# Three of the four gate tiles and the output projection of a hybrid decoder step, computed with seven half products instead of eight

## What was changed

The gate tiles mb1 to mb3 and all four tiles of `w_out` go through `seven_products`, each with 28 calls of a 128 x 128 weight on 272 tokens in place of 32. mb0 stays as it was, with mb0's second half written after `out_norm(2)` and `(3)`. Seven sums of weights per layer are added on GpSimd. The sums of the normed activations (`gsum`) are formed on GpSimd, the last one in place once gb1 is done; those of the mixed rows (`msum`) on VectorE, after every second row of `mix`. The gate partials are copied by ScalarE and added by VectorE before the sigmoid; those of the output projection are added into `xT` by VectorE. The first product of `w_out` starts on single rows of `mix`, where all eight were awaited before. pb4 to pb7 use the other pool of banks. GpSimd's load of the convolution state stands after the first five weight sums, and its wait for the feed-forward activation sums is gone.

```diff
-SEVENS = [f"{kind}{i}" for i in range(1, FFN // WCOLS) for kind in "ug"] + [f"d{n}" for n in range(len(DOWN))]
+COPIED = [f"mb{i}" for i in range(1, 4)] + [f"{kind}{i}" for i in range(1, FFN // WCOLS) for kind in "ug"]
+ADDED = [f"wo{i}" for i in range(4)] + [f"d{n}" for n in range(len(DOWN))]
+SEVENS = COPIED[0:3] + ADDED[0:4] + COPIED[3:] + ADDED[4:]
 SEVEN_AT = {name: n for n, name in enumerate(SEVENS)}
+COPIED_AT = {name: n for n, name in enumerate(COPIED)}
+ADDED_AT = {name: n for n, name in enumerate(ADDED)}
...
-        sums = [kv_kT[:, 1536 * i:1536 * i + 1536].rearrange("p (s k n) -> p s k n", s=3, k=4) for i in range(2)]
+        rows4 = qT[:, :, :].rearrange("p r n -> p (r n)")
+        sums = [v.rearrange("p (s k n) -> p s k n", s=3, k=4) for v in (kv_kT[:, 2304:3840], rows4[:, 0:1536])]
         hsum = carve(TOFF + 2176, 4, 4, HALF)
-        strip = [kv_kT[:, 3072 + HALF * i:3072 + HALF * i + HALF] for i in range(6)]
-        strip += [qT[:, :, :].rearrange("p r n -> p (r n)")[:, HALF * i:HALF * i + HALF] for i in range(8)]
+        gsum = [carve(12224 + 1088 * i, 4, HALF) for i in range(2)] + [carve(8704, 4, HALF)]
+        mstrip = [carve(14400, HALF)] + [carve(9856 + HALF * i, HALF) for i in range(8)] + [carve(12224 + HALF * i, HALF) for i in range(3)]
+        msum = [mstrip[3 * j:3 * j + 3] for j in range(4)]
...
+                gp.wait_ge(*S.at(gp, "kd_ready", 1))
+                low, high = hT[:, 0:4, :], hT[:, 4:8, :]
+                gp.tensor_tensor(gsum[0], low[:, :, HALF:NT], low[:, :, 0:HALF], ALU.subtract).then_inc(*S.inc(gp, "g_sum"))
+                gp.wait_ge(*S.at(gp, "g_sum", 1))
+                gp.tensor_tensor(gsum[1], high[:, :, HALF:NT], gsum[0], ALU.subtract).then_inc(*S.inc(gp, "g_sum"))
+                gp.wait_ge(*S.at(gp, "g_sum", 2))
+                gp.tensor_tensor(gsum[2], high[:, :, 0:HALF], gsum[1], ALU.subtract).then_inc(*S.inc(gp, "g_sum"))
...
-                for name in SEVENS:
+                weight_sums("mb1")
+                gp.wait_ge(*S.filled(gp, "gb1"))
+                gp.tensor_tensor(low[:, :, HALF:NT], high[:, :, HALF:NT], low[:, :, HALF:NT], ALU.subtract).then_inc(*S.inc(gp, "g_sum"))
+                gp.wait_ge(*S.filled(gp, "pa7"))
+                for name in ("mb2", "mb3", "wo0", "wo1"):
+                    weight_sums(name)
+                gp.wait_ge(*S.at(gp, "state_stored"))
+                gp.wait_ge(*S.at(gp, "arena_ffn"))
+                gp.nop().then_inc(*S.inc(gp, "settled"))
+                gp.dma_start(cst[0:16, :], ins["state_conv"][one].rearrange("o b k f -> (o b k) f")).then_inc(*S.inc(gp, "conv_in", 16))
+                for name in SEVENS[5:]:
...
+            def gate_seven(i, pool):
+
+                n = COPIED_AT[f"mb{i}"]
+                ready = [S.at(pe, "g_sum", t) for t in (1, 2, 4, 3)]
+                taken = [S.at(pe, "copied", 3 * n + t + 1) for t in range(3)] + [S.at(pe, "met", n + 1)]
+                seven_products(f"mb{i}", pool, f"gb{2 * i}", f"gb{2 * i + 1}", 4, lambda k: hT[:, k, 0:HALF], lambda k: hT[:, 4 + k, 0:HALF], lambda k: hT[:, 4 + k, HALF:NT],
+                               (ready[0], lambda k: gsum[0][:, k, :]), (ready[1], lambda k: gsum[1][:, k, :]),
+                               (ready[2], lambda k: hT[:, k, HALF:NT]), (ready[3], lambda k: gsum[2][:, k, :]), taken)
+
+            def out_seven(i):
+
+                ready = [S.at(pe, "m_sum", 12 + t) for t in (1, 3, 2, 4)]
+                taken = [S.at(pe, "added", 4 * i + t + 1) for t in range(4)]
+                seven_products(f"wo{i}", "TS"[i % 2], f"wo{2 * i}", f"wo{2 * i + 1}", 4, lambda k: mix[:, 2 * k, 0:HALF], lambda k: mix[:, 2 * k + 1, 0:HALF], lambda k: mix[:, 2 * k + 1, HALF:NT],
+                               (ready[0], lambda k: msum[k][0]), (ready[1], lambda k: msum[k][1]),
+                               (ready[2], lambda k: mix[:, 2 * k, HALF:NT]), (ready[3], lambda k: msum[k][2]), taken,
+                               ready=None if i else lambda k: S.at(pe, "mix", 2 * k + 1))
...
                 out_norm(0)
                 out_norm(1)
+                sb_ = wload("mb0")
+                fm("S", "gb0", sb_, 0)
+                out_norm(2)
+                out_norm(3)
+                fm("S", "gb1", sb_, P)
                 for i in range(2):
-                    for mm_ in (2 * i, 2 * i + 1):
-                        sb_ = wload(f"mb{mm_}")
-                        for c in range(2):
-                            fm("S", f"gb{2 * mm_ + c}", sb_, P * c)
-                            if mm_ == 0 and c == 0:
-                                out_norm(2)
-                                out_norm(3)
+                    if i == 0:
+                        gate_seven(1, "S")
+                    else:
+                        gate_seven(2, "S")
+                        gate_seven(3, "T")
                     w = ring[:, wload(f"pb{i}"), :].rearrange("p (h n) -> p h n", n=512)
                     for c in range(4):
-                        product("T", f"pb{4 * i + c}", lambda k: w[:, k, P * c:P * c + P], lambda k: BT[:, k, :], GH,
+                        product("TS"[i], f"pb{4 * i + c}", lambda k: w[:, k, P * c:P * c + P], lambda k: BT[:, k, :], GH,
                                 ready=("bt_head", 0) if i == 0 and c == 0 else None)
-                pe.wait_ge(*S.at(pe, "mix", KC))
-                for mm_ in range(4):
-                    s = wload(f"wo{mm_}")
-                    w = ring[:, s, :].rearrange("p (k n) -> p k n", n=256)
-                    for c in range(2):
-                        product("T", f"wo{2 * mm_ + c}", lambda k: w[:, k, P * c:P * c + P], lambda k: mix[:, k, :], KC)
+                for i in range(4):
+                    out_seven(i)
...
-                for m in range(KC):
+                def take(name, i, ticket, out):
+
+                    act.wait_ge(*S.at(act, "part", 5 * SEVEN_AT[name] + i + 1))
+                    run(out, PS[:, S.banks(act, ticket), 0:HALF], ACT.Copy).then_inc(*S.inc(act, "copied"))
+
+                def take_last(ticket, out):
+
+                    act.wait_ge(*S.filled(act, ticket))
+                    run(out, PS[:, S.banks(act, ticket), 0:HALF], ACT.Copy).then_inc(*S.drain(act, ticket))
+
+                for m in range(2):
                     act.wait_ge(*S.filled(act, f"gb{m}"))
                     b = S.banks(act, f"gb{m}")
-                    if m >= 4:
-                        act.wait_ge(*S.at(act, "mix", m - 3))
-                    run(two(sB[m % 4]), pair2(b), ACT.Sigmoid).then_inc(*S.drain(act, f"gb{m}"))
+                    run(two(sB[m]), pair2(b), ACT.Sigmoid).then_inc(*S.drain(act, f"gb{m}"))
+                for i in range(1, 4):
+                    c, name = 2 * i, f"mb{i}"
+                    g0, g1 = sB[c % 4], sB[(c + 1) % 4]
+                    if i >= 2:
+                        act.wait_ge(*S.at(act, "mix", c - 2))
+                    take(name, 0, f"gb{c}", g0[:, 0:HALF])
+                    take(name, 1, f"gb{c + 1}", g1[:, HALF:NT])
+                    take(name, 2, f"gb{c}", g0[:, HALF:NT])
+                    act.wait_ge(*S.drained(act, f"gb{c + 1}"))
+                    run(g0, g0, ACT.Sigmoid).then_inc(*S.inc(act, "gate_b"))
+                    take_last(f"gb{c}", g1[:, 0:HALF])
+                    act.wait_ge(*S.drained(act, f"gb{c}"))
+                    act.wait_ge(*S.at(act, "met", COPIED_AT[name] + 1))
+                    run(g1, g1, ACT.Sigmoid).then_inc(*S.inc(act, "gate_b"))
...
-                    raw_and_square(k, f"wo{k}", PR_FFN, 0)
+                    raw_and_square(k, f"wo{k + 1 - 2 * (k % 2)}", PR_FFN, 0)
...
+                def add_seven(name, first, second, d0, d1):
+
+                    n, at = COPIED_AT[name], SEVEN_AT[name]
+                    z = S.banks(dv, second)
+                    dv.wait_ge(*S.at(dv, "part", 5 * at + 4))
+                    dv.wait_ge(*S.at(dv, "copied", 3 * n + 1))
+                    tt(d0[:, 0:HALF], PS[:, z + 1, 0:HALF], d0[:, 0:HALF], ALU.add).then_inc(*S.inc(dv, "dve_step"))
+                    dv.wait_ge(*S.at(dv, "part", 5 * at + 5))
+                    dv.wait_ge(*S.at(dv, "copied", 3 * n + 2))
+                    tt(d1[:, HALF:NT], PS[:, S.banks(dv, first), 0:HALF], d1[:, HALF:NT], ALU.add).then_inc(*S.inc(dv, "met"))
+                    dv.wait_ge(*S.filled(dv, second))
+                    dv.wait_ge(*S.at(dv, "copied", 3 * n + 3))
+                    tt(d0[:, HALF:NT], PS[:, z, 0:HALF], d0[:, HALF:NT], ALU.add).then_inc(*S.drain(dv, second))
+                def add_rows(name, first, second, pair, beside):
+
+                    at, n, bx, bz = SEVEN_AT[name], ADDED_AT[name], S.banks(dv, first), S.banks(dv, second)
+                    x0, x1 = xT[:, 2 * pair, :], xT[:, 2 * pair + 1, :]
+                    dv.wait_ge(*S.at(dv, "part", 5 * at + 1))
```

(160 more changed lines are left out.)

## The computation

```
P = rmsnorm(x) @ w_in                 # 1024 wide input; gA, gB are 1024 columns each of P
A = sparse attention(P);  B = gated linear attention(P)          # 512 wide each
mix = sigmoid(gA) * (A @ w_pa) + sigmoid(gB) * (B @ w_pb)
x += mix @ w_out                                                   # 1024 x 1024
h2 = rmsnorm(x);  u, g = split(h2 @ w_up)
x += (gelu(causal_conv3(u)) * g) @ w_down
```

## The kernel as it stood

| what | value |
| --- | --- |
| median of 3 runs | 2200.66 us (2198.23 to 2205.04) |
| the profiled execution's own time, and its span | 2216.76 us, 2214.9 us |
| TensorE (PE) busy | 2160.3 us, 98% of the span |
| share of PE in the chain that ended last | 90% |
| VectorE (DVE), ScalarE (ACT), GpSimd (POOL) busy | 48%, 23%, 22% |
| granted TensorE clock | 0.992 |

### One profiled run, no edit

The page is one execution under the profiler, slowest core; times in us unless marked ns, Lnnn a source line. Parts: engine busy times, 40 slices in busy tenths (PEclk is TensorE's granted clock), DMA queues, the critical chain, the costliest instruction groups (busy, mean ns, idle before and its releaser), DMA issues.

```text
span 2214.9 us, 30179 instructions
## 1 busy us (share of the span) xinstructions
PE 2160.3 (98%) x12119; PEld 1732.5 (78%) x12119; DVE 1065.3 (48%) x2228; ACT 501.3 (23%) x1076; POOL 495.9 (22%) x501
## 2 busy tenths in 40 slices
PE   8998999999999999999999989999999999999999
PEld 7787866778887888888877867767788878888887
DVE  5466646554115555543326666465441265555522
ACT  3124124432011222210112231354220212222100
POOL 5140010001002443444331300100100034444442
PEclk9999999999999999999999999999999999999999
DMA  5674541112221222222283736210122212222222
GB/s 155 233 249 166 218 153 39 39 41 98 76 80 57 88 84 76 89 78 80 66 286 113 269 120 246 97 39 20 60 98 80 73 60 77 94 77 79 77 85 73
DMA packets 172302, 237.52 MB, mean 107 GB/s; under 512 B 39551, under 2 KB 151680, under 8 KB 169408
## 3 DMA queue, kind: packets, MB, share of 16 engines
q1 hardware_dynamic: 153320, 133.11, 19.6%
q0 software_dynamic: 18400, 102.36, 12.5%
q10 hardware_dynamic: 444, 0.12, 0.0%
HBM read 222.76 MB, written 21.11 MB: 110 GB/s over the span
## 4 chain that ended last, share of the span: by engine, by line
PE 90%; DVE 4%; ACT 2%; DMA 2%; issue 1%; another core or an unknown queue 1%; POOL 0%; DVEq 0%; SPq 0%; ACTq 0%; POOLq 0%
PE PS L918 36%; PE PS L863 27%; PE PS L1029 5%; PE PS L885 4%; PE PS L911 3%; PE PS L1363 2%; PE PS L1280 2%; PE PS L1291 2%; PE PS L429 2%; DMA arena<-in_cache_kv_slc_dram,idx 2%; ACT arena L1574 1%; PE PS L1238 1%; DVE arena L2263 1%; PE PS L1263 1%
## 5 line engine op out<-in xcount | busy, mean ns | idle before, releaser
L863 PE MATMUL PS<-hT,ring 128*128 128x272 f32 x1792 | 425.9, 397 | 5.7 <-issue 2.4
L863 PEld LDWEIGHTS PS<-hT,ring 128*128 128x128 f32 x1792 | 341.5, 192 | 84.7 <-issue 15.2
L1574 ACT ACTIVATE arena<-PS 128x272 f32<-128x272 f32 (+12 forms) x426 | 173.5, 432 | 816.2 <-PE PS L918 221.7
L918 PE MATMUL PS<-arena,ring 128*128 128x272 f32 x1232 | 303.1, 393 | 0.9 <-DVE xT L1932 0.6
L1932 DVE TENSOR_TENSOR arena<-PS,arena 128x272 f32<-128x272 f32 (+4 forms) x204 | 98.7, 493 | 365.4 <-PE PS L918 189.6
L918 PEld LDWEIGHTS PS<-arena,ring 128*128 128x128 f32 x1232 | 233.8, 190 | 49.6 <-issue 1.7
L918 PE MATMUL PS<-arena,kv_kT 128*128 128x272 f32 x912 | 224.3, 395 | 4.4 <-ACT arena L1574 4.4
L815 POOL TENSOR_TENSOR kv_kT<-ring 128x512 f32<-128x512 f32 (+1 forms) x64 | 82.8, 1293 | 607.5 <-PE PS L918 454.9
L1932 DVE TENSOR_TENSOR xT<-PS,xT 128x272 f32<-128x272 f32 (+1 forms) x184 | 85.8, 466 | 267.0 <-PE PS L918 183.5
L918 PEld LDWEIGHTS PS<-arena,kv_kT 128*128 128x128 f32 x912 | 174.2, 191 | 41.3 <-ACT arena L1574 5.3
L863 PE MATMUL PS<-arena,ring 128*128 128x272 f32 x768 | 177.2, 393 | 3.2 <-DVE arena L1932 3.2
(11 more groups left out here) (337 smaller groups left out, 2480.3 us busy)
## 6 DMA issues: line engine op xcount, KB each, us to landing
ring<-in_w_up_dram SPq DMA_DIRECT2D x88, 512.0 KB, 4.5
ring<-in_w_in_dram SPq DMA_DIRECT2D x68, 512.0 KB, 4.5
ring<-in_w_down_dram SPq DMA_DIRECT2D x32, 512.0 KB, 4.4
arena<-in_state_kv_win_dram POOLq DMA_DIRECT2D x4, 2048.0 KB
ring<-in_w_out_dram SPq DMA_DIRECT2D x16, 512.0 KB, 4.0
out_dram<-in_state_kv_win_dram POOLq DMA_DIRECT2D x2, 4064.0 KB, 39.8
ring<-in_w_down_dram SPq DMA_DIRECT2D x16, 384.0 KB, 3.5
ring<-in_w_in_dram SPq DMA_DIRECT2D x16, 256.0 KB, 4.8
```

The source lines that it names most:

```text
L863: mm = pe.matmul(PS[0:m, b + a, 0:HALF], weight(k), rhs(k)[:, HALF * a:HALF * a + HALF], start=(k == 0), stop=(k == nk - 1))
L918: mm = pe.matmul(PS[:, bank, 0:HALF], weight[:, k, :], rhs(k), start=(start and k == 0), stop=(stop and k == kc - 1), skip_group_check=not ...
L1574: return nc.scalar.activation(out, in_, func, **kw)
```

## On the chip

Run time went down by 0.85%.

The changed kernel takes 2182.56 us (median of 4 runs, 2180.94 to 2184.49) against 2201.94 us for the kernel before: ratio 0.9915, 95% interval 0.9903 to 0.9927, so 19.4 us less (16.1 to 21.4 by the interval). The forecast was 2173 us.

What follows compares the result with a forecast made beforehand. TensorE was taken to set the time where the change acts. From 2200.7 us, 25.7 us of removed work and 2.6 us of shorter waits came off and 1 us of new waits was added: 2173.4 us, predicted 2173, range 2165 to 2184.

Steps and rivals of the forecast that it cites:

- The removed work: Gate tiles and output projection: seven of eight half products save TensorE 1.83 us a tile, 25.7 us over 14 tiles.
- The wait ahead of the output projection: Merge stage: TensorE's 1.57 us wait for VectorE's last mix row nearly goes, 1.3 us a layer, 2.6 us in all.
- The 1 us for new hand-overs of PSUM banks: Merge stage's 14 tiles: waits for ScalarE, about 2 us by the existing seven-product stages' rate, taken as 1 us lost.
- the strongest case for a slower kernel: Each of 14 tiles stands twice at PSUM hand-overs, 2.4 us each: 68 us lost against 28 gained, 2240 us; slower 0.03.
- The step that failed: GpSimd's added work: four weight sums of 1.29 us, 5.2 us per tile against 12.84 us of TensorE, with slack before each.

## Afterwards

### Why the prediction was right in its range and too high in its gain

The forecast was 2173 us (2165 to 2184); 2182.6 came, near the upper end. The main cause of the measured outcome: TensorE was freed of 28.2 us of work and waiting in the merge stages (gate columns, `w_pb` and `w_out`, one such stage a layer), and about 11 us of it were given back in the prompt's attention, where three new GpSimd subtractions of 2.5 us in each layer hold up VectorE and with it TensorE. 28.2 - 11.0 = 17.2 us by the traces; the medians say 19.4 (16.1 to 21.4). That 2182.6 still lies in the range is partly luck, since no term of the forecast allowed for this cost.

- **The removed work was right.** It was put at 1.83 us for each of 14 tiles, 25.7 us, plus 1.3 us a layer for a shorter wait ahead of the output projection, 28.3 us in all. From the norms ahead of the gate tiles to the mean product ahead of the feed-forward part the trace has 157.91 us before and 143.78 us after, in each layer alike: 14.1 us, 28.2 us in two layers.
- **The wait ahead of the output projection was right.** It fell from 1.57 to 0.31 us, since the first half product runs on rows of the mix that are there already.
- **The 1 us for new hand-overs of PSUM banks was not needed.** It was scaled from a row of the kernel before, 9.7 us in four waits for ScalarE. That row counts weight loads and matmuls apart: TensorE's matmuls stood twice, 4.4 us in all, in the feed-forward part, and still do. In the merge stage of the changed kernel they wait for nothing but the 0.31 us above. With the output projection alone at seven products the kernel took 2183.1 us, 17.7 us less than before, as its 8 tiles and the shorter wait would have it (17.2). So the strongest case for a slower kernel, two lost hand-overs on every tile, did not come.
- **The step that failed** is the one that priced GpSimd's added work. It weighed four weight sums of 1.29 us against 12.84 us of TensorE for a tile, found slack, and left it there; the three subtractions of the activations, which run at another place, had no term at all. Their own 7.5 us a layer lie on an idle engine. What they cost is the time of another: a multiply of 128x2 elements in VectorE's softmax took 2.46 us in place of 0.16, TensorE then stood for 3.3 us a layer, and its granted clock was 0.50 (1.2 GHz) just behind that. The attention's stretch of TensorE's program, the same in both kernels, grew from 165.7 us to 171.75 and 170.74 us, 11.0 us in two layers.
- **Shown by three runs.** With the three subtractions put into the kernel before, and nothing else, it took 2210.6 us against 2200.8. With them moved to a place where VectorE only adds from PSUM, the changed kernel took 2172.6 us in place of 2182.6. That this is the forecast's 2173 is partly chance, since its four runs are two at 2169 and two at 2176 to 2177. With them left in place but cut into four pieces each, it took 2175.5 us. In both of these the attention's stretch was back at 165.7 us.

The Trainium skill, page "SBUF — State Buffer", section "Who interferes with whom", says that a VectorE instruction with two SBUF inputs contends with a GpSimd instruction that reads SBUF, and that the second to issue is blocked until the first has finished. The trace agrees for the two held instructions of 128x2 elements, which read two SBUF tensors: they end 0.02 us behind GpSimd's subtractions, and cutting those shortens the hold. The third that was held, which scales 128x384 elements by a column, ends 0.22 us behind GpSimd's third subtraction, though its record starts 0.02 us ahead of it; which of the two issued first, no run here shows. Had this been read with the diff, the place of the three subtractions would have been the first thing to look at.

### What to carry to other kernels

Work moved to an idle engine is not free because that engine is idle: look up what the others do at the very place where it will run, above all short VectorE instructions with both operands in SBUF on a chain that TensorE waits for. Three GpSimd instructions of 2.5 us in a row held three steps of such a chain here, one each, and 3.3 us of wait on TensorE came with another 2.6 us (layer 0) or 1.7 us (layer 1) of slower clock. Both remedies that were tried worked: put the work where VectorE reads PSUM, or cut it into short pieces.

### What the runs showed of the hardware that was not expected

- A VectorE instruction on 128x2 elements took 2.46 us beside a GpSimd subtraction of two SBUF operands, 0.16 us without it.
- Cutting GpSimd's subtractions has a price of its own. Twelve pieces took 9.3 us where the three whole ones took 7.5: in layer 0 nine of them took 0.75 to 0.77 us each, more than a quarter of 2.49 (0.62). The other three took 0.88 to 0.95 us, each beside one of VectorE's scalings of the scores, and some of the nine ran beside one too, so whether VectorE held them is not shown.
- TensorE's granted clock also fell with no idle time just before. With the subtractions later, PE was busy throughout from 484 to 500 in layer 0. The clock was 1.00 up to 490, 0.69 from 490 to 492, while 64 small records on a 32*64 part of the array ran (487.73 to 492.38), and 0.50 behind them:

```profile
492.00:496.00 4.00, 4.00 (x12) 2.86 (x9) 0.69 (x1) 0.00 (x0) 2.21 (x4) 0.50 0.16 49
```

The same place in layer 1 of the changed kernel ran at 1.00, and what sets the fall off is not shown. The stretch from those products to the norms took 23.84, 25.5 or 27.14 us in the different traces, and the kernel before has both the first and the last of these in its two layers. So up to 3.3 us a layer come and go with the clock whatever the kernel, and differences between two executions are worth reading only stage by stage.
